# Two-layer hybrid recurrent decoder step: norm rounding, embedding projections, gated mixer order, and x and y transfers

### What is the reference?

```python
for i in range(DEPTH):
    mix, st = token_mixers(rmsnorm(h, prm['norm_mix'][i]), ...)   # four mixers: GLA, retention, gated delta, SSD
    h = h + mix
    u = rmsnorm(h, prm['norm_ffn'][i])
    h = h + (swiglu(u, ...) if i % 2 == 0 else moe_swiglu(u, ...))
    gate = jax.nn.sigmoid(rmsnorm(h, prm['norm_ple'][i]) @ prm['ple_w_gate'][i])
    h = h + gate * (p[i] @ prm['ple_w_proj'][i])
y = rmsnorm(h, prm['norm_final'])
```

### What was edited?

Four edits, and the removal of two loops that issue nothing (they would prepare two tiles that are never split).

1. Norms: for an activation that comes from `u`, `u_highs` rounds blocks 0 and 1 in two instructions instead of one, and PE's first tile behind a norm waits for them one by one.
2. Embedding stage: the second `pproj` tile puts its first two column blocks in banks 6 and 7, and waits for ACT only ahead of the last two. ACT copies pproj 0 before it rounds `u`; the copy of pproj 1 becomes two.
3. Gated mixer on DVE: `take_vk` and the clearing of the bank stand behind level 0's subtraction and ahead of slot 0's `low`; the clearing and filling of `qg` and `dd` stand behind slot 1's `low`; `sub(0)` and `sub(1)` stand behind slot 2's `low`.
4. `x` is loaded in two halves behind the small constants, with a semaphore each; `y` is stored in two halves.

```diff
         @block.sync
-            sp.dma_start(h.rearrange("p k t -> p (k t)"), io["x"]).then_inc(x_in, 16)
-            head = P + 1
+            head, half = P + 1, KD // 2 * TOK
             sp.dma_start(const[:, 0:head], io["const"][:, 0:head]).then_inc(norm_const_in, 16)
+            for q in range(2):
+                sp.dma_start(h.rearrange("p k t -> p (k t)")[:, half * q:half * q + half],
+                             io["x"][:, half * q:half * q + half]).then_inc(x_in[q], 16)
...
                     for k in range(KD):
-                        if k % 2 == 0:
+                        if k < 2:
+                            pe.wait_ge(u_high_ready, KD * event + k + 1)
+                        elif k % 2 == 0:
                             pe.wait_ge(u_high_ready, KD * event + k + 2)
...
-                if kind == "pproj" and b == 1:
-                    pe.wait_ge(stream_act, taken_before(t, "act"))
...
                     for o in range(4):
+                        if b == 1 and o == 2:
+                            pe.wait_ge(stream_act, taken_before(t, "act"))
                         for k in range(2):
-                            last = mm(bank(M + o)[:, 0:TOK], w[2 * o + k], ple_in[:, k, :], start=k == 0, stop=k == 1)
+                            last = mm(bank(M + (4 * b + o) % 6)[:, 0:TOK], w[2 * o + k], ple_in[:, k, :], start=k == 0, stop=k == 1)
...
                 for j in range(0, KD, 2):
-                    act.wait_ge(sem, count + (j // 2 + 1) * step)
-                    A(u_high[:, j:j + 2, :], src[:, j:j + 2, :], ACT.Copy).then_inc(u_high_ready, 2)
+                    if j == 0 and step == 2:
+                        for i in range(2):
+                            act.wait_ge(sem, count + i + 1)
+                            A(u_high[:, i, :], src[:, i, :], ACT.Copy).then_inc(u_high_ready, 1)
+                    else:
...
                 norm(3 * L + 2)
+                take(("pproj", L, 0, 0))
                 u_highs(u_event(L, "ple"), u, u_ready, KD * (3 * L + 2), 2)
...
-                for b in range(2):
-                    take(("pproj", L, 0, b))
+                take(("pproj", L, 0, 1))
...
                 for lv, w in enumerate(LEVELS):
-                    if lv == 1:
-                        take_vk(L, GLA)
-                        V.memset(ps_t[:, M:M + 4, 0:PAIR], 0.0).then_inc(cross_zero, 1)
-                        V.memset(qg, 0.0).then_inc(dve_step, 1)
...
-                        V.memset(dd, 0.0)
...
                     last.then_inc(ldiff_ready, 1)
+                    if lv == 0:
+                        take_vk(L, GLA)
+                        V.memset(ps_t[:, M:M + 4, 0:PAIR], 0.0).then_inc(cross_zero, 1)
                     fill(L, GLA, lv)
...
+                    if lv == 1:
+                        V.memset(qg, 0.0).then_inc(dve_step, 1)
...
+                    if lv == 2:
+                        sub(0)
+                        sub(1)
...
-                sub(0)
-                sub(1)
...
-            pool.wait_ge(u_ready, KD * (3 * DEPTH + 1))
-            pool.dma_start(io["y"], u.rearrange("p k t -> p (k t)")).then_inc(y_out, 16)
-            pool.wait_ge(y_out, 16)
+            half = KD // 2 * TOK
+            for q in range(2):
+                pool.wait_ge(u_ready, KD * 3 * DEPTH + 4 * q + 4)
+                pool.dma_start(io["y"][:, half * q:half * q + half],
+                               u.rearrange("p k t -> p (k t)")[:, half * q:half * q + half]).then_inc(y_out, 16)
+            pool.wait_ge(y_out, 32)
```

More of the change, by code:

```diff
@@ L304, in build @@
         norm_const_in = semaphore("norm_const_in")
-        x_in = semaphore("x_in")
+        x_in = [semaphore(f"x{q}_in") for q in range(2)]
         tile_done = semaphore("tile_done")
@@ L1418, in u_highs @@
                 for j in range(0, KD, 2):
-                    act.wait_ge(sem, count + (j // 2 + 1) * step)
-                    A(u_high[:, j:j + 2, :], src[:, j:j + 2, :], ACT.Copy).then_inc(u_high_ready, 2)
+                    if j == 0 and step == 2:
[3 more added lines that the diff above has]
+                    else:
+                        act.wait_ge(sem, count + (j // 2 + 1) * step)
+                        A(u_high[:, j:j + 2, :], src[:, j:j + 2, :], ACT.Copy).then_inc(u_high_ready, 2)
             def take(x):
@@ L1437, in take @@
                 elif kind == "pproj":
-                    A(ple_pj[:, 4 * b:4 * b + 4, :], ps_t[:, M:M + 4, 0:TOK], ACT.Copy).then_inc(stream_act, 1)
+                    if b == 0:
+                        A(ple_pj[:, 0:4, :], ps_t[:, M:M + 4, 0:TOK], ACT.Copy).then_inc(stream_act, 1)
+                    else:
+                        A(ple_pj[:, 4:6, :], ps_t[:, M + 4:M + 6, 0:TOK], ACT.Copy)
+                        A(ple_pj[:, 6:8, :], ps_t[:, M:M + 2, 0:TOK], ACT.Copy).then_inc(stream_act, 1)
                 elif b < NCONV[n]:
@@ L2026, in gla, with sub @@
                 zq, zk = zset[0][:, 0:2, 0:TOK], zset[0][:, 2:4, 0:TOK]
-                for lv, w in enumerate(LEVELS):
-                    if lv == 1:
-                        take_vk(L, GLA)
-                        V.memset(ps_t[:, M:M + 4, 0:PAIR], 0.0).then_inc(cross_zero, 1)
-                        V.memset(qg, 0.0).then_inc(dve_step, 1)
[L2032 to L2035, removed]
-                        V.memset(dd, 0.0)
+                def sub(jj):
+                    if jj >= 2:
+                        dve.wait_ge(sub_ps, BAND * L + jj - 1)
+                    o, g = runs(dd[:, jj % 2], jj), runs(gt, jj)
+                    tt(o, g, g[:, :, :, 0:1].to_broadcast([P, 2, TOK // BAND, BAND - jj]), ALU.subtract).then_inc(diff_ready, 1)
+                for lv, w in enumerate(LEVELS):
                     if lv >= 2:
@@ L2044, in gla @@
                     last.then_inc(ldiff_ready, 1)
+                    if lv == 0:
+                        take_vk(L, GLA)
+                        V.memset(ps_t[:, M:M + 4, 0:PAIR], 0.0).then_inc(cross_zero, 1)
                     fill(L, GLA, lv)
[L2047 to L2051, removed]
+                    if lv == 1:
+                        V.memset(qg, 0.0).then_inc(dve_step, 1)
+                        dve.wait_ge(dve_step, steps.next())
+                        for half, r in enumerate((slice(0, 64), slice(64, 128))):
+                            last = tt(qg[r, 0:2, half, :], zq[r, :, 256:288], egp[r, 0:2, :], ALU.mult)
+                        last.then_inc(qg_ready, 1)
+                        V.memset(dd, 0.0).then_inc(dve_step, 1)
+                        dve.wait_ge(dve_step, steps.next())
+                    if lv == 2:
+                        sub(0)
+                        sub(1)
                 def mul(jj):
@@ L2433, in experts @@
                     square(3 * L + 2, b)
-            dve.wait_ge(x_in, 16)
-            for b in range(KD):
-                square(0, b)
+            for q in range(2):
+                dve.wait_ge(x_in[q], 16)
+                for b in range(4 * q, 4 * q + 4):
+                    square(0, b)
             for t in range(AHEAD):
@@ L2468, in _ @@
                 u_lows(u_event(L, "ple"), u)
-                if L == 1:
-                    for t in range(EXPERT_AT, EXPERT_AT + AHEAD):
-                        if t in S_OF:
-                            low(t)
                 for b in range(2):
```

5 lines of the change are left out of this document (1 added, 4 removed).

### Where does the old version spend its time?

One profiled execution on the slowest core, in us unless ns is written; L12 is line 12 of the kernel. 1 busy time (PEld: TensorE's weight loads), 2 busy tenths in 40 slices (PEclk: granted clock), 3 DMA queues, 4 the chain that ended last, 5 costly groups with the idle time before them and its releaser, 6 DMA issues.

```text
span 2555.6 us, 36507 instructions
## 1 busy us (share of the span) xinstructions
PE 2378.2 (93%) x14562; PEld 2060.8 (81%) x14562; DVE 1628.2 (64%) x1902; ACT 1094.3 (43%) x1300; POOL 183.0 (7%) x249
## 2 busy tenths in 40 slices
PE   7899989989999988999899998899999999999986
PEld 6888979866999977798888767777877878778765
DVE  4444673455655464454852745689898898988965
ACT  3331432122444243233321231466666666666643
POOL 0110201112000000211110110000000000000000
PEclk8988999688999999889897888799999999999988
DMA  5323432022455442333321302789998899988942
GB/s 183 115 86 114 144 110 68 33 104 85 143 165 168 132 152 86 105 116 124 118 94 40 113 33 82 262 316 344 330 335 321 312 346 329 330 322 316 347 153 82
DMA packets 163735, 457.40 MB, mean 179 GB/s; under 512 B 9864, under 2 KB 10410, under 8 KB 161010
## 3 DMA queue, kind: packets, MB, share of 16 engines
q1 hardware_dynamic: 159938, 432.13, 47.8%
q0 software_dynamic: 3632, 22.95, 2.5%
HBM read 444.04 MB, written 11.00 MB: 178 GB/s over the span
## 4 chain that ended last, share of the span: by engine, by line
PE 39%; DVE 8%; issue 3%; ACT 1%; DMA 0%; DVEq 0%; SPq 0%; POOL 0%; ACTq 0%; POOLq 0%
PE ps L1303 4%; PE ps L1305 4%; PE ps L1304 4%; DVE weights_low L2340 4%; PE ps L1322 3%; PE ps L1323 3%; PE ps L1324 3%; PE ps L764 2%; PE ps L797 2%; PE ps L765 2%; PE ps L766 2%; PE ps L1288 1%; PE ps L913 1%; PE ps L1271 1%; PE ps L1103 1%
## 5 line engine op out<-in xcount | busy, mean ns | idle before, releaser
L2340 DVE TENSOR_TENSOR weights_low<-expert_raw,weights_high 128x2048 fp32r<-128x2048 f32 x264 | 603.9, 2290 | 74.3 <-PE ps L1324 49.4
L1672 ACT ACTIVATE weights_high<-expert_raw 128x2048 fp32r<-128x2048 f32 x264 | 506.7, 1919 | 259.4 <-PE ps L1305 165.1
L764 PE MATMUL ps<-u_high,mix_high 128*128 128x288 f32 x1800 | 564.4, 314 | 6.6 <-DVE mix_low L1792 4.9
L765 PE MATMUL ps<-u_low,mix_high 128*128 128x288 f32 x1800 | 549.8, 305 | 0.0
L766 PE MATMUL ps<-u_high,mix_low 128*128 128x288 f32 x1800 | 546.8, 304 | 0.0
L1792 DVE TENSOR_TENSOR mix_low<-ring,mix_high 128x1024 fp32r<-128x1024 f32 x254 | 316.2, 1249 | 283.4 <-ACT mix_high L1413 271.9
L764 PEld LDWEIGHTS ps<-u_high,mix_high 128*128 128x128 f32 x1800 | 356.9, 198 | 19.6 <-issue 12.3
L765 PEld LDWEIGHTS ps<-u_low,mix_high 128*128 128x128 f32 x1800 | 357.2, 198 | 0.9
L766 PEld LDWEIGHTS ps<-u_high,mix_low 128*128 128x128 f32 x1800 | 356.9, 198 | 0.0
L1413 ACT ACTIVATE mix_high<-ring 128x1024 fp32r<-128x1024 f32 x254 | 266.9, 1053 | 165.2 <-DMA ring<-in_stream 64.3
L1303 PE MATMUL ps<-weights_high,gathered_high 128*128 128x512 f32 x704 | 279.2, 397 | 3.3 <-DVE gathered_low L2352 3.3
(11 more groups left out here) (389 smaller groups left out, 3153.4 us busy)
## 6 DMA issues: line engine op xcount, KB each, us to landing
expert_raw<-in_stream SPq DMA_DIRECT2D x264, 1024.0 KB, 6.1
ring<-in_stream SPq DMA_DIRECT2D x290, 512.0 KB, 3.3
mixer_memory<-in_state POOLq DMA_DIRECT2D x8, 1024.0 KB, 5.7
state_s<-mixer_memory POOLq DMA_DIRECT2D x8, 1024.0 KB, 4.9
mixer_memory<-in_const POOLq DMA_DIRECT2D x2, 1240.0 KB, 5.9
h<-in_x SPq DMA_DIRECT2D x1, 1152.0 KB, 5.3
y<-arena POOLq DMA_DIRECT2D x1, 1152.0 KB, 4.4
state_p<-mixer_memory POOLq DMA_DIRECT2D x8, 128.0 KB, 4.9
```

The lines of the kernel that those rows point to most:

```text
L764: mm(out, high[k], u_high[:, k, :], start=k == 0, stop=False)
L765: mm(out, high[k], u_low[:, k, :], start=False, stop=False)
L1672: A(w_high[:, n % HIGHS], raw[n % RAWS], ACT.Copy).then_inc(w_high_ready, 1)
L2340: tt(w_low[:, n % LOWS], raw[n % RAWS], w_high[:, n % HIGHS].bitcast(F32), ALU.subtract).then_inc(w_low_ready, 1)
```

### How fast was the old version?

| | |
|---|---|
| three runs | 2554.68, 2556.91 (median), 2557.40 us |
| the profiled execution | 2557.54 us |
| its span, first to last instruction | 2555.60 us |
| PE busy | 2378.2 us, 93% |
| DVE busy | 1628.2 us, 64% |
| ACT busy | 1094.3 us, 43% |
| DMA queue q1 (SP) | 432.13 MB, 47.8% of 16 engines' span |

### What did the forecast say?

PE, busy 93% of the span, was taken as the bound, so only its waits could give time. Gains of 12.5 + 8.7 + 0.5 + 1.4 - 0.2 = 22.9 us took 2557.5 to 2534.6 us, range 2529 to 2543.

### Faster or slower?

Faster: a run takes 0.71% less time than it did.

The changed kernel took 2540.22 us (median of 6 runs, 2534.76 to 2543.84), the kernel before, on the same chip in turn with it, 2557.15 us. The ratio is 0.9929, 95% interval [0.9916, 0.9943]: 18.2 us less, between 14.6 and 21.5. The same kernel timed once more later gave 0.9926 (experiment 9). The prediction was 2534.6 us in a range of 2529 to 2543. Direction and range held. The time lies above the forecast's own range of 2531 to 2538 (2537.65 us the second time lies just inside it), and the gain, 18.2 and 18.9 us, was 4.0 to 4.7 us smaller than the sum of 22.9. One of the 15 runs of the kernel before beside experiments 5 to 8 took 4432.6 us, with every other between 2555 and 2560, and is left out of their ratios.

The account below looks back on a forecast made before the run.

Parts of the forecast that it names:

- the sum of 22.9: Whole kernel: total predicted gain in us, 12.5 + 8.7 + 0.5 + 1.4 - 0.2.
- the forecast's own range: Whole kernel's time: 2531 to 2538 us around the forecast of 2534.6, given a chance of 0.68.
- Gated mixer, 12.5 us: Mixer, both layers: early clearing removes PE's 4.02 us wait and the slow stretch behind; 5.6 + 6.9 us, bounds 5.8 to 12.9.
- Rival 1: Gated mixer: moved DVE pieces make PE wait at levels 2 and 3; 6.7 us given back, 2541.3 us; chance 0.11.
- Embedding stage, 8.7 us: Gate tile 0 starts 4.3 and 5.3 us earlier, less 0.9 for a clock fall; bounds 4.4 to 9.6.
- rival 2: Embedding stage: clock falls behind both idle times, losing 1.75 and 3.1 us; 2538.6 us; chance 0.08.
- the prediction's own signs of being wrong: PE's mixer idle time only moving to levels 2 to 5, clock falling ahead of gate tile 0, mean clock under 0.915.
- Norms, 0.5 us: Two norms, 0.25 us each from PE's earlier start; nothing at layer 1's mixer and embedding stages; bounds 0 to 0.8.
- Ends: Program's start and end: `y` in halves gains 1.4 us (bounds 0 to 1.5), `x` in halves costs 0.2 (0 to 0.45).
- rival 3: Embedding stage: second pproj tile was hidden anyway, something else holds gate tile 0; 2543.3 us; chance 0.03.
- rival 4: Later mixer steps: another two slow stretches vanish, worth 4.9 us; 2529.7 us; chance 0.05.
- Rival 5: Whole kernel: denser work lowers PE's mean clock; gain gone at 0.911, 2565.3 us at 0.908; chance 0.05.

Follow-up runs that it names:

- experiment 9: The changed kernel timed once more, word for word: 0.9926 of the kernel before.
- experiment 5: Kernel before with only ACT's order changed (first pproj tile taken ahead of the rounding of `u`), banks still four: 0.9975, 6.4 us less.
- experiment 6: Changed kernel with DVE's `low` for gate tile 0 ahead of the `u_lows`, and the second pproj tile in the old four banks: 0.9901 of the kernel before.
- experiment 7: Changed kernel with the moved `qg`, `dd` and `sub` pieces put back, the bank's clearing still early: 0.9925 of the kernel before.
- experiment 8: Changed kernel with DVE's `low` for gate tile 0 ahead of the `u_lows`, and `x` in one transfer: 0.9898 of the kernel before.
- experiment 2: Kernel before with the embedding stage's edit alone: 0.9971, 7.4 us less.
- experiment 4: Changed kernel with DVE's `low` for gate tile 0 ahead of the four `u_lows`: 2529.35 us, 0.9896 of the kernel before.
- experiment 12: Changed kernel with 9 (layer 0) and 15 (layer 1) unused constant products filling PE's wait ahead of gate tile 0: 0.9912 of the kernel before.
- experiment 1: Kernel before with the gated mixer's edit alone: 0.9946, 13.8 us less.
- experiment 3: Kernel before with the norms' edit and the halves of `x` and `y` alone: 1.0006, between 0.8 us less and 3.8 us more.
- Low first: Changed kernel with DVE's `low` for gate tile 0 ahead of the four `u_lows`; mean ratio of four timings 0.9896 of the kernel before.
- experiment 10: Changed kernel with DVE's `low` for gate tile 0 ahead of the `u_lows`, timed once more word for word: 0.989 of the kernel before.

### Why was the prediction right, and where its sizes were off?

- **Gated mixer, 12.5 us: right.** 5.8 and 7.1 us by the rows (predicted 5.6 and 6.9), 13.8 us by the edit alone. The clearing was PE's last wait, and the slow stretch went with it. First masking at 119.22, forecast about 119.2; to that digit it is luck, since the stretch began 0.22 us later than before and gained 0.2 us more than forecast. The 0.57 us for level 0's products were two of its eight records; all eight took 0.72 us in the changed kernel, and nothing hung on it. That layer 1 would gain 1.3 us more than layer 0 was read from one execution, and other executions of the old order don't show it everywhere (experiment 2: 40.4 us in layer 0, 40.1 in layer 1).
- **Rival 1 (DVE becomes the bound): not there.** Putting the pieces back changes the masking by 0.14 us, and PE's rows of the changed kernel in layer 0 have no idle time at levels 0 to 4 and 1.53 us at level 5 (1.69 before).
- **Embedding stage, 8.7 us: the mechanism right, the charge for the clock mis-sized.** Gate tile 0 started 4.3 and 5.3 us earlier, as worked out, and DVE's `low` was the new last wait. The step that failed reads "I charge nothing in layer 0 and half of 1.75 in layer 1". In the profiled execution the clock fell in both layers, and 1.35 and 1.4 us of the gain were lost: 6.9 us remained. That is rival 2's mechanism, at 2.75 us where rival 2 had 1.75 + 3.1, and one of the prediction's own signs of being wrong. In layer 0 the fall is a matter of the execution (experiments 2 and 7 had none). For layer 1 the charge didn't follow its own reason: the nearer row, 3.33 us of idle time with a clock of 0.50 behind it, stood for a whole fall and not for half of one.
- **Six banks: no part of that gain.** I let the second tile start at once in two free banks and had it done at 900.8, ahead of the `low`. It needn't have been: with four banks it is also done ahead of it (experiment 5).
- **Norms, 0.5 us: 0.3.** The first product comes 0.73 us earlier, but the second half of the tile only 0.16, at two norms. At layer 1's mixer the second half gains nothing (12.45 us from the sums' start, before and after), as forecast, but not for the reason given: `u_high` ended PE's idle time there too (4.50 us before, 3.77 now), nothing else came last, and the first product comes 0.73 us earlier. In experiments 4 and 12 the second half comes after 12.06 and 12.02 us. The forecast of nothing was luck.
- **Ends: 1.4 for `y` and a loss for `x`, right.** `y` 1.4 us by the rows, `x` 0.2 to 0.3 lost.
- **The sum.** 12.9 + 6.9 + 0.3 + 1.4 - 0.3 = 21.2 us by these stretches, where I had 22.9. The span shows 19.4, the medians 18.2 and 18.9. The 2 to 3 us between stretches and medians are inside the times' intervals (14.6 to 21.5 the first time, 15.3 to 22.2 the second). They lie in places without an edit, where two executions of one program differ by up to 5.6 us. The three parts alone (experiments 1 to 3: 13.8 and 7.4 us less, 1.5 us more) add up to 19.7 us. Whether a part of the difference is owed to the change (denser work ahead, another fall later) stays open: experiment 3, whose edits gain 1.4 us by their rows, also came out no faster, at a lower mean clock. The forecast's time of 2534.6 us was missed by 5.6 us, beyond its own range; what held is the wider one.
- **Rivals 3 to 5**: hidden anyway is refuted by experiments 2 and 5. Rival 5's lower mean clock didn't come (0.921 and 0.918, against 0.920). For rival 4 nothing shows beyond the two stretches behind level 0.

Low first is the best version: medians of 2527.9 to 2532.7 us over its four timings (experiments 4, 6, 8 and 10), 25 to 28 us under the kernel before. It was to be read from the trace before the change: the `low` that would be the last wait stood behind four `u_lows` that gate tile 0 doesn't need at its start.

### What carries over to other kernels?

When a wait goes, ask at once which instruction ends the next one, and whether it must stand where it stands in its engine's order: here a moved line was worth another 7 us, and two extra banks nothing. Price an idle time of the bound engine as its length plus the slow start behind it, and take a range for the second part, since the same idle time was followed by a slow start in one execution and by none in another. Judge edits of one or two us by their own stretch in the trace: the time of a whole run scatters by more.

### What was not expected of the hardware?

- The clock fell behind 2.21 us of idle time in one execution (window at 0.53) and stayed at 1.00 behind 2.22 in another; at 84 us into the program, behind 1.48 us, the same kernel had 1.00 once and 0.58 the next time.
- A product of a plain 128 by 128 constant by 128 columns stands as two records and kept PE 0.23 to 0.24 us (2.17 us for 9 of them, 3.51 for 15), more than a split tile's product of 288 columns at the full clock (0.13 us from one start to the next).
- Filling a wait with work that nobody uses kept the clock up and was worth 1.5 us per place against an execution in which it fell; with twice as much filling the real work came 1.55 us late in layer 0, and the stage still came out even.
